# Program entry of a hybrid decoder trunk: VectorE takes all eight modulation chunks, TensorE only turns x and sums the result

## The chip, the core and the metric

One core of a Trainium2 chip runs the whole kernel. The metric is the device time of one execution in microseconds (us), the median of several runs. The engines named below are TensorE (PE in the rows; PEld is its weight load), VectorE (DVE), ScalarE (ACT), GpSimd (POOL) and SyncE (SP), which issues most transfers.

## The reference, cut to what matters

Two decoder layers, each a token mixer and a SwiGLU network, with a conditioning vector `c` that shifts, scales and gates every sub-layer. What the change touches is the very start of layer 0: the norm of `x` and the first two of the six modulation vectors.

```python
cond = jax.nn.silu(c)                                  # (1, 1024)
for l in range(DEPTH):                                 # DEPTH = 2
    mod = (cond @ w_mod[l] + b_mod[l])[:, None, :]     # w_mod[l]: (1024, 6144)
    sh1, sc1, g1, sh2, sc2, g2 = jnp.split(mod, 6, axis=-1)
    h = rms_norm(x, norm_gains[l, 0]) * (1.0 + sc1) + sh1
    y = token_mixer(h, w_in[l], ...)
    ...
```

`x` is 1024 tokens by 1024 features, all in float32.

## The kernel before

P is 128, D and S are 1024, KT is 8 (the blocks of 128 features), NT is 8 (the tiles of 128 tokens), MOD1 is 16 (the 128-wide columns of `sh1` and `sc1` together). Every engine has a program of its own, written out by hand in the order in which it runs; semaphores (`s_...`) tie them together, and an engine that waits holds up everything behind it in its own program.

At entry SyncE loads x in four transfers, then eight chunks of `w_mod` into `mod_first` (chunk k holds rows 128k to 128k+127 and the 2048 columns of `sh1` and `sc1`, 1 MB each; `s_ml[k]` tells of the landing), then the first weight slots of `w_in` into `raw`. The program up to the first big matmul has these strands:

- **The norm of x.** ScalarE sums the squares, GpSimd takes the root (L895), VectorE scales tiles 0 to 3 (L1747) and ScalarE tiles 4 to 7 (L1149).
- **The turning of x.** `first_turn(t)` on TensorE (L2605) transposes tile t in eight pieces into one of three pairs of PSUM banks; ScalarE empties it into `x_turned` (L1153). From t = 3 on a turn waits until ScalarE has emptied the pair that it reuses.
- **The modulation.** `cond @ w_mod` over the 2048 columns is split over the chunks. TensorE multiplies chunks 0 and 1 itself (L2613: 16 matmuls a chunk, each with a 128x128 weight load and one moving column, into the 16 columns of `ps[:, 0]`). VectorE multiplies chunks 2 to 7 by their scalar of `cond` and adds them up in `first_acc` (L1786 the first, L1790 the other five, 128x2048 each). At last TensorE sums `first_acc` over its partitions by 16 matmuls with a column of ones, on top of its own two chunks (L2620).
- **The first weights.** ScalarE rounds `raw` (`hi_low` L1120 and `hi` L1113) and VectorE makes the remainder (`lo_low` L1698 and `lo` L1691); SyncE refills a slot of `raw` when `lo` has freed it.
- **The join.** VectorE adds the bias to the sums (L1798, `nmod`), makes the scale and shift columns (L1768, L1769), and then ScalarE (L1160) and VectorE (L1809, L1817) make the two halves of h in `hT`, block by block, behind which TensorE starts the projections (L2665, L2667, L2580 to L2582: "the columns" below).

In TensorE's program the strands stand in this order: chunk 0, turns 0 to 2, chunk 1, turns 3 to 7, sums. In VectorE's: scale tiles 0 to 3, twelve small copies into `kept`, chunks 2 to 7, `lo_low`, `lo`, `nmod`. In ScalarE's: scale tiles 4 to 7, empty turns 0 to 7, `hi_low`, `hi`.

Of the kernel before, what the change touches and what calls it, by code (L numbers as in the profile page):

```python
# [16 lines left out]
ACT = mybir.ActivationFunctionType  # L17
ALU = mybir.AluOpType
AX = mybir.AxisListType

D = 1024
S = 1024
L = 2
P = 128
KT = D // P
NT = S // P
# [62 lines left out]
MOD1 = 2 * KT  # L89
# [90 lines left out]
def build(nc, x, c, w_mod, b_mod, gains, w_in, w_gate, b_gate, gla_norm, lam_w, diff_norm,  # L180
          rel_bias, w_out, w_gu, w_down, consts, onehot, skew, gates, acts_d, sums_d, mod_d, out):
    ctx = ExitStack()
    with ctx:
# [17 lines left out]
        mod_first = sb("mod_first", [P, KT, MOD1 * P], over="hT")  # L201
# [3 lines left out]
        F = sb("F", [P, JT * S])  # L205
        W = sb("W", [P, 5 * 1024])
        cst = sb("cst", [P, NCONST])
        ones = sb("ones", [P, P])
# [13 lines left out]
        cond = sb("cond", [P, KT])  # L222
        nmod = sb("nmod", [P, MODS])
        mhalf = sb("mhalf", [P, 32])
        st = sb("st", [P, 96])
        ast = sb("ast", [P, 56])
        ps = ctx.enter_context(nc.psum_tensor("ps", [P, 8, 512], F32))
# [11 lines left out]
        Fx, Fxt, Fv4, Fj = 0, 8192, 16384, 20480  # L239
# [197 lines left out]
        first_acc = W[:, 2432:4480]  # L437

        S_SS, S_MS, S_RS = 0, 24, 48
# [19 lines left out]
        s_rows, s_cond = sem("s_rows"), sem("s_cond")  # L459
        s_ml = [sem(f"s_ml{k}") for k in range(KT)]  # L460
        s_mfa = sem("s_mfa")
        s_xa = sem("s_xa")
# [14 lines left out]
        s_xn, s_tr, s_v, s_va = sem("s_xn"), sem("s_tr"), sem("s_v"), sem("s_va")  # L477
# [90 lines left out]
        def kn(a):  # L568
            return a.rearrange("p (k n) -> p k n", k=KT)

        x_turned = F[:, Fxt:Fxt + KT * S].rearrange("p (k s) -> p k s", k=KT)
# [535 lines left out]
        def _(act):  # L1107
# [14 lines left out]
            def pair(r):  # L1122
                return ps[:, 2 * r:2 * r + 2, :].rearrange("p a b -> p (a b)")
# [19 lines left out]
            for l in range(0, L):  # L1143
                def first_norm():

                    act.wait_ge(s_n1rs, 2)
                    for t in range(4, NT):
                        o = F[:, Fx + D * t:Fx + D * t + D]
                        nc.scalar.activation(o, o, ACT.Copy, scale=st[:, S_RS + t:S_RS + t + 1]  # L1149
                                             ).then_inc(s_xa, 1)  # L1150
                    for t in range(NT):
                        act.wait_ge(s_tr, t + 1)
                        nc.scalar.activation(x_turned[:, :, t * P:t * P + P], kn(pair(1 + t % 3)),  # L1153
                                             ACT.Copy).then_inc(s_va, 1)
                    hi_low(l)
                    hi(l, 1)
                    act.wait_ge(s_par, 2)
                    act.wait_ge(s_va, NT)
                    for k in range(KT):
                        nc.scalar.activation(hT[:, 0, k, :], x_turned[:, k, :], ACT.Identity,  # L1160
                                             scale=cur[:, P_A + k:P_A + k + 1],
                                             bias=cur[:, P_B + k:P_B + k + 1]).then_inc(s_hh, 1)
# [518 lines left out]
        def _(dve):  # L1681
            v = nc.vector
# [48 lines left out]
            def first_mean(g):  # L1731

                dve.wait_ge(s_n1ss, 4 * g + 4)
                v.tensor_scalar(st[:, S_MS + 4 * g:S_MS + 4 * g + 4],
                                st[:, S_SS + 4 * g:S_SS + 4 * g + 4],
                                1.0 / D, EPS, ALU.mult, ALU.add).then_inc(s_n1ms, 1)
# [8 lines left out]
            for t in range(4):  # L1745
                o = F[:, Fx + D * t:Fx + D * t + D]
                v.tensor_scalar(o, o, st[:, S_RS + t:S_RS + t + 1], None, ALU.mult).then_inc(s_xn, 1)  # L1747
            first_mean(1)
            dve.wait_ge(s_le, 1)
            for l in range(L):  # L1750
                o = R_REST - P_GN
# [9 lines left out]
                last = v.tensor_copy(kept[:, l, o + P_BG:o + P_BG + 2],  # L1761
                                     cols[:, 68 + 2 * l:70 + 2 * l])
# [15 lines left out]
                return v.tensor_tensor(cur[:, 24 + P_G:24 + P_G + KT], m[:, 3 * KT:4 * KT],  # L1778
                                       gains_l[:, 3 * KT:4 * KT], ALU.mult)

            def first_chunk(k):

                dve.wait_ge(s_ml[k], 16)
                if k == 2:
                    dve.wait_ge(s_cond, 1)
                    v.tensor_scalar(first_acc, mod_first[:, k, :], cond[:, k:k + 1], None, ALU.mult  # L1786
                                    ).then_inc(s_mfa, 1)
                else:
                    dve.wait_ge(s_mfa, k - 2)
                    v.scalar_tensor_tensor(first_acc, mod_first[:, k, :], cond[:, k:k + 1], first_acc,  # L1790
                                           ALU.mult, ALU.add).then_inc(s_mfa, 1)

            for k in range(2, KT):
                first_chunk(k)
            lo_low(0)
            lo(0, 1)
            dve.wait_ge(s_mfa, KT - 1)
            v.tensor_tensor(nmod[:, 0:MOD1], ps[:, 0, 0:MOD1], kept[:, 0, R_BM:R_BM + MOD1],  # L1798
                            ALU.add).then_inc(s_modv, 1)
            dve.wait_ge(s_modv, 1)  # L1800
# [3 lines left out]
            for l in range(0, L):  # L1804
# [48 lines left out]
                for i in range(4):  # L1853

                    o = Flg + 512 * i
# [716 lines left out]
        def _(pe):  # L2572
            mm = nc.tensor.matmul

            def pair(r):
                return ps[:, 2 * r:2 * r + 2, :].rearrange("p a b -> p (a b)")
# [18 lines left out]
            def first_turn(t):  # L2595

                if t < 4:
                    pe.wait_ge(s_xn, 4 + t + 1)
                else:
                    pe.wait_ge(s_xa, t - 3)  # L2600
                if t >= 3:
                    pe.wait_ge(s_va, t - 2)
                for k in range(KT):
                    o = Fx + D * t + P * k
                    last = nc.tensor.transpose(pair(1 + t % 3)[:, P * k:P * k + P], F[:, o:o + P],  # L2605
                                               ident)
                last.then_inc(s_tr, 1)

            pe.wait_ge(s_cond, 1)
            for k in range(2):  # L2610
                pe.wait_ge(s_ml[k], 16)
                for j in range(MOD1):
                    mm(ps[:, 0, j:j + 1], mod_first[:, k, j * P:j * P + P], cond[:, k:k + 1],  # L2613
                       start=(k == 0 and j == 0), stop=False, skip_group_check=True)
                for t in range(3) if k == 0 else range(3, NT):
                    first_turn(t)
            pe.wait_ge(s_ones, 1)
            pe.wait_ge(s_mfa, KT - 2)
            for j in range(MOD1):
                last = mm(ps[:, 0, j:j + 1], first_acc[:, j * P:j * P + P], ones[:, 0:1],  # L2620
                          start=False, stop=True, skip_group_check=True)
            last.then_inc(s_mfa, 1)
            pe.wait_ge(s_modv, 1)

            for l in range(0, L):
# [82 lines left out]
                for i in range(4):  # L2708
                    p, hf = i // 2, i % 2
                    last = three(ps[:, 4 + i, :], lambda z: wsp[0:2 * LOW, 0, z, p * P:p * P + P],  # L2710
                                 lambda z: gaT[:, z, hf * HALF:hf * HALF + HALF], True, True)
# [105 lines left out]
                for t in range(NT):  # L2817
# [9 lines left out]
                    for h in range(HEADS):  # L2827
                        p, b = h // 2, DK * (h % 2)
                        last = mm(ps[:, 5, h * P:h * P + P], Wke[:, p * P:p * P + P],
                                  Wqe[t % 2][h % 2][:, p * P:p * P + P], start=True, stop=True)  # L2830
# [4 lines left out]
                    for e in range(2):  # L2835
                        for h in range(HEADS):
                            p, b = h // 2, DK * (h % 2)
                            o = Fgv + 512 * t + h * DV
# [10 lines left out]
                    for h in range(HEADS):  # L2849
                        o = Fgv + 512 * t + h * DV  # L2850
# [296 lines left out]
```

## Time and profile before

| | before |
|---|---|
| median of three runs | 2398.86 us (2397.3 to 2400.42) |
| the profiled execution | 2399.79 us, of which the span of the core is 2398.0 us |
| TensorE busy | 2336.8 us, 97% of the span |
| VectorE busy | 1624.9 us, 68% |
| ScalarE busy | 979.8 us, 41% |
| GpSimd busy | 290.2 us, 12% |
| mean granted clock of TensorE | 0.991 of full speed |
| the chain of work that ended last | TensorE 86%, VectorE 7%, ScalarE 2%, transfers 1% |

The chain of work that ended last is found by walking back from the last instruction, at each step to whatever released it. Times in the views count from the start of the span. Of TensorE's clock the chip grants one of two levels, 1.2 or 2.4 GHz; the views show them as 0.50 and 1.00. The first change of level that this trace has on record is at 28.41 us; ahead of it the view prints 1.00 whatever the level was, and the level is read from the durations of equal instructions. A matmul in float32 appears as two rows of weight load and matmul, so 16 matmuls are 32 rows.

### The profile page before, as it was taken

Reading aid. Unit: us, or ns where it says so; the run is one execution under the profiler, and the core shown is the slowest. Engines: PE = TensorE matmul, PEld = TensorE weight load, DVE = VectorE, ACT = ScalarE, POOL = GpSimd, SP = SyncE. Lnnn points to the kernel's source line nnn. Section 1 sums busy time; section 2 is a strip of 40 time slices with the busy share of each in tenths; the row PEclk is TensorE's granted clock in tenths of the full one; section 3 lists DMA queues with packets and bytes.
Section 4 is the critical chain, followed back from the end, with each engine's and each line's share of the span. In section 5 each row is a group of like instructions: output and inputs, shape, how many; then the busy total and the mean of one; then the engine's idle time right before and its main releaser. Section 6 shows DMA issues by size and latency. Waiting matters only on the chain.

```text
span 2398.0 us, 30615 instructions
## 1 busy us (share of the span) xinstructions
PE 2336.8 (97%) x11394; PEld 1885.4 (79%) x11394; DVE 1624.9 (68%) x2718; ACT 979.8 (41%) x1870; POOL 290.2 (12%) x356
## 2 busy tenths in 40 slices
PE   7999999999999999999989999999999999999997
PEld 6778777788788888888768887777888888888885
DVE  6775577667877777576762556776687777655766
ACT  5312355644333333344763225555543333324453
POOL 0526300021000000220120010000200000003001
PEclk8999999999999999999999999999999999999999
DMA  7977301131555464673431111102324554227434
GB/s 287 331 248 207 101 27 27 36 123 62 155 180 174 167 202 134 177 216 97 128 122 48 36 36 45 27 27 80 114 71 167 184 198 171 82 68 237 146 105 148
DMA packets 210755, 311.29 MB, mean 130 GB/s; under 512 B 13063, under 2 KB 145080, under 8 KB 206640
## 3 DMA queue, kind: packets, MB, share of 16 engines
q1 hardware_dynamic: 182688, 205.50, 26.6%
q0 software_dynamic: 27920, 103.84, 13.1%
q8 instruction: 91, 1.49, 0.3%
q14 instruction: 56, 0.46, 0.1%
HBM read 243.48 MB, written 71.02 MB: 131 GB/s over the span
## 4 chain that ended last, share of the span: by engine, by line
PE 86%; DVE 7%; issue 2%; ACT 2%; DMA 1%; POOL 1%; SPq 0%; ACTq 0%; DVEq 0%; POOLq 0%
PE ps L3050 32%; PE ps L3089 15%; PE ps L2580 7%; PE ps L2582 7%; PE ps L2581 7%; PE ps L2930 6%; PE ps L2876 3%; PE ps L2907 3%; DVE F L1836 2%; PE ps L2895 1%; DVE ast L1929 1%; DMA F<-in_w_mod 1%; PE ps L2858 1%; PE ps L2644 1%; DVE wsp L1691 1%
## 5 line engine op out<-in xcount | busy, mean ns | idle before, releaser
L3050 PE MATMUL ps<-hT,wsp 128*128 128x512 f32 x1440 | 333.5, 389 | 2.6 <-issue 2.6
L3050 PEld LDWEIGHTS ps<-hT,wsp 128*128 128x128 f32 x1440 | 269.9, 188 | 60.0 <-issue 4.0
L2580 PE MATMUL ps<-hT,wsp 128*128 128x512 f32 (+1 forms) x744 | 310.2, 417 | 5.0 <-DVE F L2000 5.0
L2582 PE MATMUL ps<-hT,wsp 128*128 128x512 f32 (+1 forms) x744 | 292.5, 393 | 0.0
L2581 PE MATMUL ps<-hT,wsp 128*128 128x512 f32 (+1 forms) x744 | 291.4, 392 | 0.0
L3089 PE MATMUL ps<-wsp,asp 128*128 128x512 f32 x1056 | 249.7, 392 | 0.2
L3089 PEld LDWEIGHTS ps<-wsp,asp 128*128 128x128 f32 x1056 | 198.1, 188 | 44.0 <-issue 1.0
L3050 PE MATMUL ps<-tsum,wasp 128*128 128x512 f32 x960 | 226.4, 392 | 0.0
L3050 PEld LDWEIGHTS ps<-tsum,wasp 128*128 128x128 f32 x960 | 180.2, 188 | 39.5 <-DVE wasp L2376 0.3
L2580 PEld LDWEIGHTS ps<-hT,wsp 128*128 128x128 f32 x744 | 141.9, 191 | 36.3 <-issue 13.2
L2582 PEld LDWEIGHTS ps<-hT,wsp 128*128 128x128 f32 x744 | 141.4, 190 | 31.0
L2581 PEld LDWEIGHTS ps<-hT,wsp 128*128 128x128 f32 x744 | 142.3, 191 | 22.5
L895 POOL TENSOR_TENSOR st<-st,mhalf 128x1 f32<-128x1 f32 (+1 forms) x74 | 73.9, 999 | 679.0 <-DVE st L2152 328.2
L2930 PE MATMUL ps<-wo_a,hT 128*128 128x512 f32 x576 | 138.1, 392 | 0.5 <-DVE hT L2041 0.5
L2930 PEld LDWEIGHTS ps<-wo_a,hT 128*128 128x128 f32 x576 | 106.8, 188 | 22.7 <-issue 1.2
L3050 PE MATMUL ps<-tsum,wsp 128*128 128x512 f32 x480 | 115.3, 389 | 0.0
L3050 PE MATMUL ps<-hT,wa 128*128 128x512 f32 x480 | 115.3, 389 | 0.0
L2287 DVE TENSOR_TENSOR asp<-F,asp 128x512 fp32r<-128x512 f32 (+1 forms) x98 | 60.8, 625 | 75.9 <-ACT asp L1509 75.9
L1691 DVE TENSOR_TENSOR wsp<-raw,wsp 128x1024 fp32r<-128x1024 f32 (+1 forms) x56 | 68.9, 1230 | 58.8 <-ACT wsp L1113 58.1
L1113 ACT ACTIVATE wsp<-raw 128x1024 fp32r<-128x1024 f32 (+1 forms) x56 | 57.6, 1033 | 124.9 <-PE ps L2582 108.5
L1046 POOL DMA_DIRECT2D acts_d<-F x38 | 20.2, 532 | 713.1 <-DVE F L2481 624.1
L3050 PEld LDWEIGHTS ps<-tsum,wsp 128*128 128x128 f32 x480 | 90.1, 188 | 18.9
(296 smaller groups left out, 4285.2 us busy)
## 6 DMA issues: line engine op xcount, KB each, us to landing
F<-in_w_mod SPq DMA_DIRECT2D x80, 512.0 KB, 5.8
raw<-in_w_in SPq DMA_DIRECT2D x48, 512.0 KB, 3.9
raw<-in_w_gate_up SPq DMA_DIRECT2D x48, 512.0 KB, 4.8
raw<-sums_d SPq DMA_DIRECT2D x88, 256.0 KB, 3.1
F<-in_w_gate_up SPq DMA_DIRECT2D x40, 512.0 KB, 5.6
acts_d<-F POOLq DMA_DIRECT2D x38, 512.0 KB, 6.7
F<-acts_d POOLq DMA_DIRECT2D x76, 256.0 KB, 4.3
raw<-in_w_down SPq DMA_DIRECT2D x66, 256.0 KB, 4.0
```

The costliest lines, as they stand in the source:

```text
L895: nc.gpsimd.tensor_tensor(st[:, into:into + w], st[:, frm:frm + w], mhalf[:, 0:w], ALU.pow).then_inc(done, 1)
L1113: nc.scalar.activation(wsp[0:np_, r, 0, 0:w], raw[0:np_, r, 0:w], ACT.Copy).then_inc(s_hi, 1)
L1691: v.tensor_tensor(wsp[0:np_, r, 1, 0:w], raw[0:np_, r, 0:w], wsp[0:np_, r, 0, 0:w].bitcast(F32), ALU.subtract).then_inc(s_lo, 1)
L2287: v.tensor_tensor(down_a(l, a, 1), acts_of(a), down_a(l, a, 0).bitcast(F32), ALU.subtract).then_inc(s_al, 1)
L2580: mm(o, a(0), b(0), start=start, stop=False)
L2581: mm(o, a(0), b(1), start=False, stop=False)
L2582: return mm(o, a(1), b(0), start=False, stop=stop)
L2876: last = mm(score_tile(b, m)[:, c0:c0 + w], F[rows, Fq + h * S + b * P:Fq + h * S + b * P + P], F[rows, Fk[h % 2] + c0:Fk[h % 2] + c0 + w] ...
L2907: last = mm(ps[:, 7, 0:DV], F[:, Fat + P * t:Fat + P * t + P], values(h, t), start=(t == 0), stop=(t == b))
L2930: last = mm(pair(p)[:, 512 * h:512 * h + 512], stat(z, k), wgt(zz, k, h), start=k == 0 and z == 0 and zz == 0, stop=k == k_end and z == 1)
L3050: last = mm(bank(j, p), block_of(p, z)[:, k * P:k * P + P], times(p, zz, k), start=p < B_A22 and k == 0 and z == 0 and zz == 0, stop=k == ...
L3089: last = mm(o, down_a(l, s, z)[:, c0:c0 + P], down_w(w, zz), start=(ph in (D_P1, D_P2, D_P7) and k == 0 and z == 0 and zz == 0), stop=k == ...
```

## The change

TensorE no longer multiplies chunks 0 and 1, and turns the eight tiles one after the other. VectorE takes all eight chunks: chunk 0 ahead of the small copies into `kept`, chunks 1 to 7 behind them, the last one in two halves of 1024 columns. TensorE sums the first half (columns 0 to 7) when it is ready, then the second. ScalarE no longer scales its four tiles first: it empties one turned tile behind each.

```diff
@@ -1144,13 +1144,14 @@
                 def first_norm():
 
                     act.wait_ge(s_n1rs, 2)
-                    for t in range(4, NT):
-                        o = F[:, Fx + D * t:Fx + D * t + D]
-                        nc.scalar.activation(o, o, ACT.Copy, scale=st[:, S_RS + t:S_RS + t + 1]
-                                             ).then_inc(s_xa, 1)
-                    for t in range(NT):
-                        act.wait_ge(s_tr, t + 1)
-                        nc.scalar.activation(x_turned[:, :, t * P:t * P + P], kn(pair(1 + t % 3)),
+                    for t in range(4, NT + 4):
+                        if t < NT:
+                            o = F[:, Fx + D * t:Fx + D * t + D]
+                            nc.scalar.activation(o, o, ACT.Copy, scale=st[:, S_RS + t:S_RS + t + 1]
+                                                 ).then_inc(s_xa, 1)
+                        u = t - 4
+                        act.wait_ge(s_tr, u + 1)
+                        nc.scalar.activation(x_turned[:, :, u * P:u * P + P], kn(pair(1 + u % 3)),
                                              ACT.Copy).then_inc(s_va, 1)
                     hi_low(l)
                     hi(l, 1)
@@ -1746,6 +1747,22 @@
                 o = F[:, Fx + D * t:Fx + D * t + D]
                 v.tensor_scalar(o, o, st[:, S_RS + t:S_RS + t + 1], None, ALU.mult).then_inc(s_xn, 1)
             first_mean(1)
+
+            def first_chunk(k):
+
+                dve.wait_ge(s_ml[k], 16)
+                if k == 0:
+                    dve.wait_ge(s_cond, 1)
+                    v.tensor_scalar(first_acc, mod_first[:, k, :], cond[:, k:k + 1], None, ALU.mult
+                                    ).then_inc(s_mfa, 1)
+                    return
+                dve.wait_ge(s_mfa, k)
+                for a in (0, S) if k == KT - 1 else (0,):
+                    o = slice(a, a + S) if k == KT - 1 else slice(0, MOD1 * P)
+                    v.scalar_tensor_tensor(first_acc[:, o], mod_first[:, k, o], cond[:, k:k + 1],
+                                           first_acc[:, o], ALU.mult, ALU.add).then_inc(s_mfa, 1)
+
+            first_chunk(0)
             dve.wait_ge(s_le, 1)
             for l in range(L):
                 o = R_REST - P_GN
@@ -1778,23 +1795,11 @@
                 return v.tensor_tensor(cur[:, 24 + P_G:24 + P_G + KT], m[:, 3 * KT:4 * KT],
                                        gains_l[:, 3 * KT:4 * KT], ALU.mult)
 
-            def first_chunk(k):
-
-                dve.wait_ge(s_ml[k], 16)
-                if k == 2:
-                    dve.wait_ge(s_cond, 1)
-                    v.tensor_scalar(first_acc, mod_first[:, k, :], cond[:, k:k + 1], None, ALU.mult
-                                    ).then_inc(s_mfa, 1)
-                else:
-                    dve.wait_ge(s_mfa, k - 2)
-                    v.scalar_tensor_tensor(first_acc, mod_first[:, k, :], cond[:, k:k + 1], first_acc,
-                                           ALU.mult, ALU.add).then_inc(s_mfa, 1)
-
-            for k in range(2, KT):
+            for k in range(1, KT):
                 first_chunk(k)
             lo_low(0)
             lo(0, 1)
-            dve.wait_ge(s_mfa, KT - 1)
+            dve.wait_ge(s_mfa, KT + 2)
             v.tensor_tensor(nmod[:, 0:MOD1], ps[:, 0, 0:MOD1], kept[:, 0, R_BM:R_BM + MOD1],
                             ALU.add).then_inc(s_modv, 1)
             dve.wait_ge(s_modv, 1)
@@ -2606,19 +2611,14 @@
                                                ident)
                 last.then_inc(s_tr, 1)
 
-            pe.wait_ge(s_cond, 1)
-            for k in range(2):
-                pe.wait_ge(s_ml[k], 16)
-                for j in range(MOD1):
-                    mm(ps[:, 0, j:j + 1], mod_first[:, k, j * P:j * P + P], cond[:, k:k + 1],
-                       start=(k == 0 and j == 0), stop=False, skip_group_check=True)
-                for t in range(3) if k == 0 else range(3, NT):
-                    first_turn(t)
+            for t in range(NT):
+                first_turn(t)
             pe.wait_ge(s_ones, 1)
-            pe.wait_ge(s_mfa, KT - 2)
-            for j in range(MOD1):
-                last = mm(ps[:, 0, j:j + 1], first_acc[:, j * P:j * P + P], ones[:, 0:1],
-                          start=False, stop=True, skip_group_check=True)
+            for half in range(2):
+                pe.wait_ge(s_mfa, KT + half)
+                for j in range(KT * half, KT * half + KT):
+                    last = mm(ps[:, 0, j:j + 1], first_acc[:, j * P:j * P + P], ones[:, 0:1],
+                              start=j == 0, stop=True, skip_group_check=True)
             last.then_inc(s_mfa, 1)
             pe.wait_ge(s_modv, 1)
```

On TensorE, the start of the program up to the first columns, before and then after (`ps<-cst,F` is a turn of x, `ps<-cond,mod_first` a chunk, `ps<-ones,W` the sums of `first_acc`, which lies in W):

```order
L2592 MATMUL ps<-W 128x384 x4
L2613 MATMUL ps<-cond,mod_first 128x1 x16
L2605 MATMUL ps<-cst,F 128x128 x24
L2613 MATMUL ps<-cond,mod_first 128x1 x16
L2605 MATMUL ps<-cst,F 128x128 x40
L2620 MATMUL ps<-ones,W 128x1 x16
L2665 MATMUL ps<-hT,wsp 32x512
```

```order
L2597 MATMUL ps<-W 128x384 x4
L2610 MATMUL ps<-cst,F 128x128 x64
L2620 MATMUL ps<-ones,W 128x1 x16
L2665 MATMUL ps<-hT,wsp 32x512
L2667 MATMUL ps<-hT,wsp 16x512
```

The two groups of 16 matmuls on the chunks are gone, the 64 turns stand together, and the 16 sums follow them with two waits in place of one.

On VectorE, from the scaling of tiles 0 to 3 to the join, before and then after (`W<-mod_first` are the chunks, `wsp<-raw` is `lo_low` and `lo`; the copies between the first and the second `kept<-W 128x48` are left as they are):

```order
L1747 TENSOR_SCALAR F<-F,st 128x1024 x4
L1734 TENSOR_SCALAR st<-st 128x4
L1752 COPY kept<-W 128x48
L1786 TENSOR_SCALAR W<-mod_first,cond 128x2048
L1790 SCALAR_TENSOR_TENSOR W<-mod_first,cond,W 128x2048 x5
L1698 TENSOR_TENSOR wsp<-raw,wsp 128x8x16
L1691 TENSOR_TENSOR wsp<-raw,wsp 128x1024
L1798 TENSOR_TENSOR nmod<-ps,kept 128x16
```

```order
L1748 TENSOR_SCALAR F<-F,st 128x1024 x4
L1735 TENSOR_SCALAR st<-st 128x4
L1756 TENSOR_SCALAR W<-mod_first,cond 128x2048
L1769 COPY kept<-W 128x48
L1762 SCALAR_TENSOR_TENSOR W<-mod_first,cond,W 128x2048 x6
L1762 SCALAR_TENSOR_TENSOR W<-mod_first,cond,W 128x1024 x2
L1699 TENSOR_TENSOR wsp<-raw,wsp 128x8x16
L1692 TENSOR_TENSOR wsp<-raw,wsp 128x1024
L1803 TENSOR_TENSOR nmod<-ps,kept 128x16
```

The first product moves ahead of the copies, and six full chunks and two half ones stand where five full ones stood.

## Rows read from the trace of the kernel before

**Rows 1.** Timeline of TensorE, 17 to 48 us: start, duration, line, count, idle before.
```profile
18.87 6.96 PE L2613 MATMUL ps<-cond,mod_first 128*128 128x1 f32 x32 [1.51 <-DMA mod_first<-in_w_mod]
25.68 4.14 PE L2605 MATMUL ps<-cst,F 128*128 128x128 f32 x24
29.66 4.85 PE L2613 MATMUL ps<-cond,mod_first 128*128 128x1 f32 x32
34.37 6.64 PE L2605 MATMUL ps<-cst,F 128*128 128x128 f32 x40
40.85 3.63 PE L2620 MATMUL ps<-ones,W 128*128 128x1 f32 x32
...
47.83 0.61 PE L2665 MATMUL ps<-hT,wsp 128*32 128x512 f32 x1 [3.34 <-DVE hT L1817]
```

**Rows 2.** Timeline of VectorE, 17 to 45 us.
```profile
17.87 2.73 DVE L1747 TENSOR_SCALAR F<-F,st 128x1024 f32<-128x1024 f32 x4
...
20.59 0.18 DVE L1752 COPY kept<-W 128x48 f32<-128x48 f32 x1
...
21.64 0.17 DVE L1761 COPY kept<-W 128x2 f32<-128x2 f32 x1
23.79 1.29 DVE L1786 TENSOR_SCALAR W<-mod_first,cond 128x2048 f32<-128x2048 f32 x1 [1.98 <-issue]
26.21 9.80 DVE L1790 SCALAR_TENSOR_TENSOR W<-mod_first,cond,W 128x2048 f32<-128x2048 f32 x4 [1.14 <-DMA mod_first<-in_w_mod]
37.37 2.35 DVE L1790 SCALAR_TENSOR_TENSOR W<-mod_first,cond,W 128x2048 f32<-128x2048 f32 x1 [1.35 <-DMA mod_first<-in_w_mod]
...
43.33 1.22 DVE L1691 TENSOR_TENSOR wsp<-raw,wsp 128x1024 fp32r<-128x1024 f32 x1 [0.65 <-ACT wsp L1113]
44.52 0.17 DVE L1798 TENSOR_TENSOR nmod<-ps,kept 128x16 f32<-128x16 f32 x1
```

**Rows 3.** Timeline of ScalarE, 17 to 45 us.
```profile
21.82 4.26 ACT L1149 ACTIVATE F<-F,st 128x1024 f32<-128x1024 f32 x4 [1.70 <-POOL st L895]
...
39.30 2.86 ACT L1153 ACTIVATE F<-ps 128x1024 f32<-128x1024 f32 x3 [0.22 <-PE ps L2605]
...
42.23 1.07 ACT L1113 ACTIVATE wsp<-raw 128x1024 fp32r<-128x1024 f32 x1
```

**Rows 4.** The chain that ended last, 17 to 50 us: its first step.
```profile
6.94 11.79 DMA mod_first<-in_w_mod
```

**Rows 5.** The line L1836 on VectorE: ns min/median/max, first and last start.
```profile
L1836 DVE SCALAR_TENSOR_TENSOR W<-F,cond,W x42: 1277/1278/1280, 646.9 to 936.0; 128x1024 f32<-128x1024 f32 x42
```

**Rows 6.** Timeline of SyncE's transfers into raw; their times from issue to landing.
```profile
15.09 17.64 SPq L746 DMA_DIRECT2D raw<-in_w_in  x1
...
DMA to landing us min/median/max: 4.0/14.0/24.1
```

**Rows 7.** Windows: stretch, then busy time of PE to POOL, granted clock, DMA share, GB/s.
```profile
31.82:38.65 6.83, 6.83 (x34) 6.83 (x34) 5.34 (x3) 1.61 (x2) 0.00 (x0) 0.50 1.07 344
38.65:45.48 6.83, 5.83 (x54) 5.75 (x52) 3.45 (x7) 4.90 (x7) 0.00 (x0) 1.00 0.18 66
45.48:52.30 6.82, 4.47 (x11) 2.77 (x12) 6.82 (x9) 6.82 (x7) 0.00 (x0) 0.50 0.96 345
52.30:59.13 6.83, 6.83 (x31) 4.57 (x30) 6.83 (x8) 1.88 (x2) 0.00 (x0) 1.00 0.11 42
```

**Rows 8.** Weight loads of the lines L2613 and L2620: ns min/median/max, first and last start.
```profile
L2613 PEld LDWEIGHTS ps<-cond,mod_first x64: 190/333/338, 18.8 to 34.1; 128*128 128x128 f32 x64
...
L2620 PEld LDWEIGHTS ps<-ones,W x32: 190/192/192, 40.7 to 44.2; 128*128 128x128 f32 x32
```

**Rows 9.** The chain that ended last, pieces from 66 to 119 us.
```profile
67.15 0.42 ACT wsp L1113
...
96.30 8.77 DMA F<-in_w_mod
...
117.74 0.29 SPq L760
118.07 10.79 DMA F<-in_w_mod
```

**Rows 10.** Waits of TensorE, 60 to 165 us: total us, times, longest.
```profile
PE ps L2580 <- DVE F L2000: 5.0, 1, 5.0
```

## The prediction

> **What bounds the entry now.** I read the timeline of each engine over the first 48 us, then the chain that ended last over the same stretch, then the granted clock. Before the columns start at 47.83 us TensorE has no big matmul to run, so the change can be worth only what it moves that start. TensorE's own program sets it now. Its chain begins with the landing of chunk 0, issued at 6.94 and 11.79 us on the way, so at 18.73 [rows 4]. Then chunk 0 takes 6.96 us, three turns 4.14, chunk 1 4.85, five turns 6.64, the sums 3.63, with no pause from 18.87 to 44.48 (40.85 + 3.63) [rows 1]. The reader is to see that the five late turns (from 34.37) stand behind chunk 1, and so does everything that follows. ScalarE empties the last of them until 42.16 (39.30 + 2.86), rounds the first weights until 43.30, VectorE's remainder ends at 44.55, and `nmod` starts at 44.52 [rows 2, 3]. Two strands meet there within 0.1 us: TensorE's sums (44.48) and ScalarE's weights (44.55). VectorE is not the bound. It ends its last chunk at 39.72 (37.37 + 2.35), having waited for landings twice, 1.14 and 1.35 us, and before its first chunk 1.98 us more [rows 2].
>
> **What the change removes.** 64 rows of L2613, 6.96 + 4.85 = 11.8 us of TensorE [rows 1]. Turn 0 can then start when tile 0 is scaled, 17.87 + 2.73/4 = 18.6 us [rows 2], instead of 25.68.
>
> **Turns and evacuations.** ScalarE starts scaling at 21.82 and has four scalings of 4.26/4 = 1.07 us and eight evacuations of 2.86/3 = 0.95 us [rows 3], so if it never waits it is through at 21.82 + 4.26 + 7.63 = 33.7 us. A turn costs between 4.14/3 = 1.4 us and 6.64/5 = 1.3 us as a mean over both clocks [rows 1]; from the fifth evacuation on it stands now and then on the path, because turn t waits for the evacuation of t-3. I allow one more turn: ScalarE is free by 35 us, and TensorE's last turn ends by about 33.5. The next weights are rounded when `raw` has landed, at the latest 15.09 + 24.1 = 39.2 [rows 6], so ScalarE's strand ends near 39.2 + 1.07 = 40.3. It no longer sets the end. Interleaving the scalings with the evacuations is costed at nothing; the cover is the wait of ScalarE for `raw`, some 4 us.
>
> **VectorE's strand.** What it gains is 1.29 us for chunk 0 (its first product, only in another place), and one more full chunk. The chain on it has to be laid out without the landings, since it now arrives late at each. Chunk 0 starts where the copies started, at 20.6, and ends at 21.9; the copies need 21.64 + 0.17 - 20.59 = 1.22 us, so chunk 1 starts at 23.2 with a handover [rows 2]. Landings: chunk 0 at 18.73 and chunk 3 at 26.21, where VectorE waited for it, are (26.21 - 18.73)/3 = 2.5 us apiece [rows 2, 4], so chunk 1 is there at 21.2 and chunk 2 at 23.7: none holds VectorE up. Four chunks in a row took 9.80 us, of which the last is 2.35, so the spacing with the handover is (9.80 - 2.35)/3 = 2.48 us [rows 2]. Six of them, 1 to 6, bring the first half of chunk 7 to 23.2 + 6 x 2.48 = 38.1 us, after its landing at 37.37. A half is an operation of 1024 columns; the same operation of that width takes 1.28 us [rows 5], so the first half is done at 39.4 and the second, which waits for nothing new, at 40.6. Full width ended at 39.72 before. VectorE is thus some 0.9 us later than before, and it replaces the landings as the bound. Behind it the short `lo_low` and `lo` (1.22 us, [rows 2]) end near 42.1.
>
> **The sums, and the step that decides.** TensorE has to wait from about 33.5 to 39.5 for the first half. The 32 rows of sums took 3.63 us before, with weight loads of 190 to 192 ns, at granted clock 1.00; the same shape on chunk 0 took 6.96 us, with loads of 333 ns [rows 1, 7, 8]. So the sums cost 3.63 at the upper level and 6.96 at the lower. Which one? Before, they ran right behind 6.64 us of turns, during which the clock had risen (0.50 until 38.65, then 1.00). After the change they come behind an idle stretch of 6 us. In the trace an idle stretch was enough: the sums ended at 44.48, the clock fell at 45.48, while nothing ran, and was still low when the columns began at 47.83 [rows 1, 7]. Nor do matmuls of this shape bring the clock up: it was 0.50 from 31.82 on while they ran until 34.37, and rose only 4.28 us into the turns [rows 1, 7]. I take the lower level, 6.96 us. The first half occupies TensorE from 39.5 to 43.0, so the second half (ready at 40.6) has to queue behind it and splitting the chunk hides nothing more than the start. End: 39.5 + 6.96 = 46.5 us. `nmod` moves from 44.5 to 46.5: **2.0 us later**. Bounds of this term: at the upper level 39.5 + 3.63 = 43.1, 1.4 us earlier; at the lower, with VectorE off by half a microsecond, 1.5 to 2.5 later.
>
> **The columns.** They start 2.0 us later, at 49.8. Before, they ran at 0.50 for 52.30 - 47.83 = 4.47 us [rows 1, 7]; half clock costs half of that. If the rise stays at 52.30 they run low for only 2.5 us and get back 1.0; if it comes 6.8 us (the length of the low stretch before, [rows 7]) after the start, they lose 1.2. I take nothing for it and keep both ends: +1.0 to +3.2 at the start of steady work. On this the Trainium skill, "TensorE: Matmul & The Clock Gate", section "Part 1: The HAM clock gate (the "warmup" mystery)", says that the gate's watch runs freely and is not restarted by the kernel, so the point of the rise differs from run to run; by it, a rise that keeps its time of 52.30 gives +1.0 in this one execution, and on the mean over runs +2.0. The two rises in these rows, 4.28 and 4.47 us into dense work, neither confirm nor refute it.
>
> **Moved transfers.** SyncE refills `raw` when `lo` frees it, at 42.1 in place of 44.55, and behind that go the first four loads of the later modulation. That is cover only: what consumes them comes after the first columns, ScalarE at 67.15 [rows 9].
>
> **Sum.** +2.0 us on the profiled execution's 2399.79 us gives 2401.8. That execution was 0.9 above the median of 2398.86, so on the median it is 2400.9 us, a change of 0.08%. About 0.2% (4.8 us) is what a measurement of this kernel can tell from no change; my forecast is slightly slower and inside that.
>
> **Rivals.**
> - *The sums run at the upper clock.* For it: the turns, 64 in a row, would raise the clock first. Against it: the idle stretch behind them. It gives 43.1 at the join, -1.4 us: 2397.5.
> - *The delay is taken back later.* From 67 to 155 us the chain lies mostly on VectorE's products and on landings of `in_w_mod` (8.77 and 10.79 us) [rows 9], and TensorE waits 5.0 us for VectorE at its end [rows 10]; a landing that kept its own time would swallow the shift. Against it: the transfers are issued when VectorE frees a buffer (SPq L760 stands between the two in the chain), and VectorE's stretch starts from ScalarE at 67.15, which follows the columns. It gives about no change: 2398.9.
> - *The other side: slower by more than 0.2%.* The columns begin on a low clock and it stays low for one more stretch as long as that of 45.48 to 52.30. That is 6.8 us more at half speed, 3.4 us: +5.4, 2404.3. It decides once the lower level lasts 5.6 us beyond its length before (2.8 us on top of 2.0). Against it: the columns leave no pause, 6.83 of 6.83 us busy from 52.30 to 59.13 [rows 7].
> - *Faster by more than 0.2%.* The last chunk lands at 37.37; one half (1.28) twice and half of the fast sums (1.8) end at 41.7, 2.8 us ahead of now, and it needs the clock to hold through the columns besides, which gives back up to 2.2 us more: 2393.9. The idle stretch on TensorE would have to be gone for that.
>
> **How the numbers follow.** Later join, as forecast: 0.60, own range 2399.3 to 2402.6. Upper clock: 0.13. Taken back: 0.20. Longer low stretch: 0.04. Faster: 0.03. Predicted is the first, 2400.9. The range reaches down to the second rival's neighbourhood, 2397.4, and up to 2403.4, which adds 0.8 to the forecast's upper end for the spread of runs (1.5 each way around the median); it leaves out the two outer cases and about half of the upper-clock case, under 2 in 10 together. Faster by over 0.2%: 0.03; within: 0.93; slower: 0.04.
>
> **What would show it.** In the profile after: turns from 18.6 and over by about 33.5; VectorE without a pause from 20.6 to 40.6, chunk 7 starting near 38.1, not at its landing; TensorE idle for some 6 us ahead of the sums; the sums 6.9 us long with loads of 333 ns at granted clock 0.50; `nmod` near 46.5 and the first column matmul near 49.8. Loads of 190 ns in the sums, or a join before 44.5, prove the deciding step wrong; a late join with an unchanged time speaks for the second rival.

## The result

The changed kernel takes 2402.05 us in the median of 20 runs against 2398.64 for the kernel before in 20 runs on the same chip: ratio 1.0015, 95% interval 1.0009 to 1.0022, so 2.2 to 5.3 us slower, 3.6 in the middle. In three more sets of runs below the kernel before had medians between 2398.9 and 2400.0; taken together the changed kernel's median of 31 runs is 2402.0 and that of the kernel before, of 118 runs, 2399.3.

The profiled execution took 2401.87 us (span 2400.1). The timeline of TensorE in it answers to [rows 1]:

```profile
18.56 4.82 PE L2610 MATMUL ps<-cst,F 128*128 128x128 f32 x24 [1.31 <-DVE F L1748]
24.90 1.06 PE L2610 MATMUL ps<-cst,F 128*128 128x128 f32 x8 [1.51 <-ACT F L1154]
...
30.76 1.98 PE L2610 MATMUL ps<-cst,F 128*128 128x128 f32 x16 [0.89 <-ACT F L1154]
39.12 6.96 PE L2620 MATMUL ps<-ones,W 128*128 128x1 f32 x32 [6.38 <-DVE W L1762]
49.41 0.60 PE L2665 MATMUL ps<-hT,wsp 128*32 128x512 f32 x1 [3.34 <-DVE hT L1822]
```

The turns are over at 32.74, eight microseconds ahead of those before. Then TensorE waits 6.38 us for VectorE's first half, and the sums last 6.96 us where they lasted 3.63. The timeline of VectorE answers to [rows 2]:

```profile
20.48 1.28 DVE L1756 TENSOR_SCALAR W<-mod_first,cond 128x2048 f32<-128x2048 f32 x1
...
22.95 17.22 DVE L1762 SCALAR_TENSOR_TENSOR W<-mod_first,cond,W 128x2048 f32<-128x2048 f32 x8
40.08 0.29 DVE L1699 TENSOR_TENSOR wsp<-raw,wsp 128x128 fp32r<-128x128 f32 x1
40.28 1.22 DVE L1692 TENSOR_TENSOR wsp<-raw,wsp 128x1024 fp32r<-128x1024 f32 x1
46.11 0.17 DVE L1803 TENSOR_TENSOR nmod<-ps,kept 128x16 f32<-128x16 f32 x1 [4.61 <-PE ps L2620]
```

From 20.48 on VectorE never waits for a landing. Its remainder of the weights is done at 41.50, and then it waits 4.61 us for the sums: one strand alone now sets the join, 1.6 us later than before (46.11 for 44.52). The windows (busy times from PE to POOL, granted clock, DMA share, GB/s) and the line of the sums answer to [rows 7] and [rows 8]:

```profile
22.66:36.32 13.66, 5.89 (x47) 4.76 (x45) 13.10 (x9) 11.58 (x12) 0.00 (x0) 1.00 1.03 401
36.32:53.38 17.06, 10.93 (x42) 9.50 (x43) 12.28 (x16) 8.15 (x8) 0.00 (x0) 0.50 0.64 222
53.38:73.86 20.48, 19.00 (x83) 12.76 (x82) 12.53 (x15) 5.68 (x7) 1.64 (x2) 1.00 0.38 131
```

```profile
L2620 PEld LDWEIGHTS ps<-ones,W x32: 289/333/333, 39.1 to 45.7; 128*128 128x128 f32 x32
```

The clock fell at 36.32, 3.6 us into the pause behind the turns, and stayed at its lower level through all the sums and into the columns until 53.38.

How far the delay gets is read where TensorE resumes after two later waits for VectorE, near 70 and near 156 us. Near 70 it is at 71.24 for 69.86 before, 1.4 us later; near 156, before and then after:

```profile
155.82 0.77 PE L2580 MATMUL ps<-hT,wsp 128*128 128x512 f32 x1 [4.96 <-DVE F L2000]
```

```profile
156.75 0.77 PE L2585 MATMUL ps<-hT,wsp 128*128 128x512 f32 x1 [4.54 <-DVE F L2005]
```

That is 0.9 us later, and at 2360 us it is still 1.0. The rest of the 2.1 us between the two spans arises in the last 40 us. TensorE's last resumption there is 1.8 us later (2369.89 for 2368.11), and then TensorE is at the lower level once more, which it was not in the kernel before:

```profile
2371.03:2374.45 3.42, 3.42 (x10) 2.64 (x9) 2.02 (x7) 1.95 (x6) 0.00 (x0) 0.50 0.57 184
```

```profile
2366.07:2387.02 20.95, 16.63 (x73) 13.44 (x72) 13.94 (x24) 5.82 (x13) 4.98 (x9) 1.00 0.42 147
```

### The profile page after: what moved, and what is told of

It is laid out like the page before. It is cut to its first block, busy times and chain, and to the rows that moved or that the text cites. A ratio compares the mean times of both kernels' runs of the same rounds, so it can differ in the third digit from the quotient of the medians.

```text
span 2400.1 us, 30491 instructions
## 1 busy us (share of the span) xinstructions
PE 2329.6 (97%) x11330; PEld 1876.7 (78%) x11330; DVE 1629.9 (68%) x2721; ACT 979.7 (41%) x1870; POOL 291.7 (12%) x356
## 4 chain that ended last, share of the span: by engine, by line
PE 85%; DVE 8%; issue 2%; ACT 1%; DMA 1%; POOL 1%; SPq 0%; ACTq 0%; DVEq 0%; POOLq 0%
PE ps L3050 32%; PE ps L3089 15%; PE ps L2585 7%; PE ps L2587 7%; PE ps L2586 7%; PE ps L2930 6%; PE ps L2876 3%; PE ps L2907 3%; DVE F L1841 2%; PE ps L2895 1%; DVE ast L1934 1%; DMA F<-in_w_mod 1%; PE ps L2858 1%; PE ps L2644 1%; DVE W L1762 1%
```

## The experiments

Each set of runs was timed against the kernel before on the same chip.

**The changed kernel once more.** No edit.

> The changed kernel itself, once more, for a second profile and more times. Clock theory (the sums run at half clock after an idle stretch of TensorE, the rest of the loss is where the clock changes fall later): the sums again take 6.96 us with weight loads of 333 ns, nmod at 46.1 within 0.2, and if this execution differs in length from the first, the difference is in stretches at granted clock 0.50 behind the join, half a microsecond of time for each microsecond of low clock. Rival (contention: the loads are slow because VectorE, ScalarE and transfers use the memory at the same time): the same 6.96 us; a difference in length would stand in waits between engines, with the low stretches alike. Median 2 to 4 us above the kernel before by both.

Median 2401.99 us of 11 runs, ratio 1.0010 (1.0001 to 1.0019). The join repeats: sums 6.96 us, `nmod` at 46.35, with the first turn 0.25 us later too. But TensorE resumes near the end of VectorE's next long stretch at 160.03 us, where the first execution did at 156.75, although it had been at the same place at 71.2 in both:

```profile
160.03 0.77 PE L2585 MATMUL ps<-hT,wsp 128*128 128x512 f32 x1 [6.29 <-DVE F L2005]
```

This difference stands in the waits between engines, as the rival put it. It is not all: 3.3 us apart near 156, the two spans end 1.9 apart, and the second has no low stretch near 2371. Both theories gave the same time, so this run separates them only there. What differs is one VectorE product and GpSimd beside it. Timelines of the first execution, VectorE and GpSimd:

```profile
73.00 4.97 DVE L1841 SCALAR_TENSOR_TENSOR F<-F,cond 128x1024 f32<-128x1024 f32 x3
...
75.58 1.29 POOL L960 TENSOR_TENSOR F<-F 128x512 f32<-128x512 f32 x1
76.83 2.29 POOL L961 TENSOR_TENSOR F<-F 128x512 f32<-128x512 f32 x1
```

and of the second:

```profile
72.95 7.84 DVE L1841 SCALAR_TENSOR_TENSOR F<-F,cond 128x1024 f32<-128x1024 f32 x3
...
75.94 1.29 POOL L960 TENSOR_TENSOR F<-F 128x512 f32<-128x512 f32 x1
77.19 1.28 POOL L961 TENSOR_TENSOR F<-F 128x512 f32<-128x512 f32 x1
78.42 1.27 POOL L963 TENSOR_TENSOR F<-F 128x512 f32<-128x512 f32 x1
```

The three products took 4.97 us in the one and 7.84 in the other. The third starts at 75.78 in the first, behind GpSimd's first operation (75.58), and takes 2.19 us; in the second it starts at 75.72, ahead of it (75.94), and takes 5.06, while GpSimd keeps its full pace.

**TensorE kept at work ahead of the sums.**

```diff
             for t in range(NT):
                 first_turn(t)
+            pe.wait_ge(s_rx, 3)
+            for _ in range(56):
+                nc.tensor.transpose(ps[:, 1, 0:P], ident, ident)
             pe.wait_ge(s_ones, 1)
```

> As the changed kernel, with 56 idle transposes of the identity (results unused, into a PSUM bank that is free then) between the last turn and the sums, so that TensorE does not idle there. Clock theory: the sums start near 39.1, run at granted clock 1.00 with loads of 190 ns and take 3.6 us, nmod at 42.8 in place of 46.1, columns from about 46.1; median 1 to 2.5 us below the kernel before, 3 to 5 below the changed kernel. Contention rival: loads stay at 333 ns, nmod stays at 46.1, median as the changed kernel.

The timeline of TensorE, and the weight loads of the sums:

```profile
32.69 6.28 PE L2618 MATMUL ps<-cst 128*128 128x128 f32 x56
39.23 4.46 PE L2623 MATMUL ps<-ones,W 128*128 128x1 f32 x32 [0.26 <-DVE W L1762]
```

```profile
L2623 PEld LDWEIGHTS ps<-ones,W x32: 186/192/334, 39.2 to 43.3; 128*128 128x128 f32 x32
```

Median loads of 192 ns with VectorE, ScalarE and transfers at work as before: contention as the cause of the 333 ns falls. The sums take 4.46 us, not 3.6: the clock fell at 41.98, inside them, and the loads behind take up to 334 ns. `nmod` comes at 43.73 instead of 46.11 to 46.35. The median is 2399.53 us, 2.5 below the changed kernel in the same set, and level with the kernel before (1.0001, 0.9992 to 1.0010), not 1 to 2.5 below it as expected.

**The same, and the pause ahead of the columns filled too** (28 transposes more behind the sums).

> As the one with 56 idle transposes ahead of the sums, and 28 more between the sums and the columns. Clock theory: besides nmod at 42.8, the columns start at about 46.1 at granted clock 1.00, so the first group of columns takes 2.3 us in place of 4.2; another 2 us off, median 3 to 4.5 us below the kernel before, and the times lie closer together than those of the changed kernel. Contention rival: no gain over the changed kernel; if the columns are bound by VectorE's halves of h rather than by the clock, no gain over the kernel with the 56 alone.

Median 2400.31 us, 0.9995 (0.9987 to 1.0004): no more than the first filling gave, within the intervals. In the profile `nmod` stands at 43.46 and TensorE resumes near 70 at 67.78, 3.4 us ahead of the changed kernel, but near 156 at 156.32, with a third product of 4.90 us. Nearly all that was won in front was gone 90 us later.

**The pause ahead of the columns filled in the kernel before.**

```diff
             last.then_inc(s_mfa, 1)
+            pe.wait_ge(s_rx, 3)
+            for _ in range(28):
+                nc.tensor.transpose(ps[:, 1, 0:P], ident, ident)
             pe.wait_ge(s_modv, 1)
```

> The kernel before with 28 idle transposes between its sums and its columns and nothing else changed. It prices the low clock of the columns alone. Clock theory: nmod stays at 44.5, the columns start at 47.8 at granted clock 1.00, the stretch at 0.50 from 45.48 to 52.30 is gone, median 1.5 to 2.5 us below the kernel before. Rival (columns bound by VectorE): no change.

Median 2396.50 us, 0.9991 (0.9982 to 0.9999), the only kernel of the whole computation whose interval lies below the one before, and so below the changed one too. By the ratio that is 2.2 us, inside the 1.5 to 2.5 expected, by the medians 3.5. In the profile the transposes ran at 0.50 for 3.41 us, took 4.92 and held the columns back to 48.89 (1.1 us more than [rows 1]); the columns then ran at 1.00 from their first matmul:

```profile
44.85:48.26 3.41, 3.41 (x18) 3.41 (x17) 3.39 (x5) 3.39 (x3) 0.00 (x0) 0.50 0.77 232
48.26:72.15 23.89, 22.42 (x101) 15.19 (x100) 16.35 (x20) 9.10 (x11) 1.64 (x2) 1.00 0.55 195
```

They ended at 67.52 instead of 68.39, 0.9 us earlier although they began 1.1 later. That is the price of a low clock on the columns, shown apart from the change. The profiled execution is 4.2 us shorter, so most of its gain lies further on: TensorE resumes near 156 at 154.37 and leaves the lower level there after 3.4 us instead of 6.8.

**The split of the last chunk undone.**

```diff
-                for a in (0, S) if k == KT - 1 else (0,):
-                    o = slice(a, a + S) if k == KT - 1 else slice(0, MOD1 * P)
+                for a in (0,):
+                    o = slice(0, MOD1 * P)
...
-                pe.wait_ge(s_mfa, KT + half)
+                pe.wait_ge(s_mfa, KT)
```

> As the changed kernel, but the last chunk is one product of 2048 columns again and TensorE waits once for it: the split undone. Clock theory: chunk 7 runs from 37.7 to 40.05 in one piece, the sums start at 40.2 in place of 39.1, still at half clock, nmod at 47.2, 1.1 us later than with the split; median 0.5 to 1.5 us above the changed kernel. Rival (the split costs as much as it gives, two products of 1024 columns being longer than one of 2048): nmod at 46.1 to 46.5 and no difference.

In the timeline of TensorE the sums again take 6.96 us, but start at 40.75 instead of 39.12 to 39.36:

```profile
40.75 6.96 PE L2620 MATMUL ps<-ones,W 128*128 128x1 f32 x32 [7.44 <-DVE W L1762]
```

`nmod` is at 47.74, 1.4 to 1.6 us later than with the split, of which 0.3 to 0.6 stand at the first turn already. So the split does what it is for, worth about 1 us at the join. The median is 2401.32 us, 1.0014 (1.0004 to 1.0023); against the changed kernel's 1.0015 and 1.0010 the loss of 0.5 to 1.5 us that was expected is not resolved.

**ScalarE's order undone** (four scalings first, then eight evacuations).

> As the changed kernel, but ScalarE scales its four tiles first and then empties the eight turned tiles, as before: that part undone. My theory, that this part is worth nothing here because ScalarE waits for raw afterwards: ScalarE's last evacuation ends by 37 us in either order, nmod at 46.1 within 0.3, median as the changed kernel within 1 us. Rival (the order sets when TensorE falls idle, and so the clock of the sums): TensorE's last turn ends a microsecond or more at another time, and the sums differ from 6.96 us.

The timeline of ScalarE:

```profile
31.43 3.77 ACT L1153 ACTIVATE F<-ps 128x1024 f32<-128x1024 f32 x4 [0.45 <-PE ps L2609]
36.71 0.31 ACT L1120 ACTIVATE wsp<-raw 128x128 fp32r<-128x128 f32 x1 [1.50 <-DMA raw<-in_w_in]
```

The last evacuation ends at 35.20, and ScalarE waits 1.50 us more for `raw`. `nmod` stands at 46.07 and the sums take 6.96 us, although the last turn ends 1.3 us later, at 34.02: the rival's condition came true and its consequence did not. The median is 2403.08 us, 1.0 to 1.1 above the changed kernel's and so at the edge of what was expected; the ratio of 1.0015 (1.0005 to 1.0025) is the changed kernel's own. This part is worth nothing that these runs resolve, and ScalarE still waits for `raw`.

**TensorE takes chunk 0 again, ahead of all turns.**

```diff
+            pe.wait_ge(s_cond, 1)
+            pe.wait_ge(s_ml[0], 16)
+            for j in range(MOD1):
+                mm(ps[:, 0, j:j + 1], mod_first[:, 0, j * P:j * P + P], cond[:, 0:1],
+                   start=j == 0, stop=False, skip_group_check=True)
             for t in range(NT):
                 first_turn(t)
...
```

In VectorE's program, not shown, chunk 0 is gone and chunk 1 is the first product.

> TensorE takes chunk 0 again, ahead of all turns, VectorE chunks 1 to 7 with the last in halves, the rest as in the changed kernel; no idle work anywhere. Clock theory: TensorE turns x until about 36.5, falls idle for about 2 us only, and runs the sums at granted clock 1.00; VectorE reaches the last chunk at its landing (37.4), the sums start at 38.8 and end at 42.4, nmod 2 us earlier than before, median 1.5 to 3 us below the kernel before. Contention rival: loads of 333 ns, sums of 6.96 us, nmod at 45.7, median 1 to 2 us above the kernel before.

The timeline of TensorE:

```profile
34.71 1.98 PE L2609 MATMUL ps<-cst,F 128*128 128x128 f32 x16 [0.89 <-ACT F L1154]
37.91 4.87 PE L2624 MATMUL ps<-ones,W 128*128 128x1 f32 x32 [1.21 <-DVE W L1762]
```

A pause of 1.21 us does not bring the clock down: the sums start at the upper level, lose it at 40.20, and `nmod` is at 42.81, 1.7 us ahead of [rows 2]. The early join was forecast (at 42.4), the fall of the clock inside the sums was not. Nor was the time: median 2400.88 us, 1.0011 (1.0002 to 1.0020), slower. TensorE resumes near 70 at 68.09 (69.86 before) but near 156 at 155.47 (155.82 before): nearly all of the lead was lost in VectorE's stretch, there with a short third product. This execution took 2399.78 us, level with the profiled one before (2399.79), so the slower median stays unexplained.

**That one with the columns' pause filled.**

> As the one in which TensorE takes chunk 0 first, and 28 idle transposes between the sums and the columns. Clock theory: nmod at 42.4 and columns from 45.8 at granted clock 1.00, median 3.5 to 5 us below the kernel before, the best of all. Rival (columns bound by VectorE): no gain over the one without them.

Median 2398.98 us, 1.0004 (0.9995 to 1.0014), not the best of all: the transposes met a clock that had fallen at 39.01, took 5.90 us and held the columns back to 49.47.

**GpSimd held back in the kernel before.**

```diff
                 if l == 0:
+                    pool.wait_ge(s_mod, 3)
                     sums_make(0)
```

> The kernel before with one wait more: GpSimd starts its first sums of w_down only when VectorE's second accumulating product of the later modulation is done, so always just behind the start of the third. Nothing near the join changes. Order theory (whether GpSimd's first operation starts before or after VectorE's third product decides that product's length, 2.1 or 5 us, and with it how late TensorE resumes near 156 us): the third product takes 4.9 to 5.1 us, TensorE resumes 88.5 to 91 us after it resumed near 70 (86.0 in the kernel before), median 2 to 4 us above the kernel before. Rival (the order is a mere companion; late transfers of w_mod set the stretch): 85 to 87 us and no change of the median.

This one missed its aim: in the profile GpSimd starts at 74.05 and the third product at 74.06, so GpSimd was still ahead, by a hair, and the product took 2.34 us. Median 2398.29 us, 1.0001 (0.9991 to 1.0011). It neither proves nor refutes the order theory.

**GpSimd's first sum ahead of its load of the bias, in the kernel before with the columns' pause filled.**

```diff
                     sums_load(1)
+                    sums_make(0)
                 pool.wait_ge(s_pe, l * SLOTS + N_WG + 1 + CREDIT)
...
                 if l == 0:
-                    sums_make(0)
                     sums_make(1)
```

> The kernel before with the 28 idle transposes between sums and columns, and GpSimd's first sum ahead of its load of the bias, so that it starts when its data has landed (66 us) and not when TensorE lets the load go. Order theory: the first sum is done by about 71 us, beside a VectorE that waits, the third product no longer stands beside its first operation, no run of the slow order; median 1 to 3 us below the kernel with the transposes alone. Rival: the second sum collides with the products in its place, and nothing is gained.

Median 2401.99 us, 1.0019 (1.0010 to 1.0028): slower than the kernel with the filled pause by 0.0028, some 6.7 us, over two sets. The rival was right that the second sum collides in the first one's place, and more was lost than it said. VectorE and GpSimd:

```profile
71.91 10.08 DVE L1836 SCALAR_TENSOR_TENSOR F<-F,cond 128x1024 f32<-128x1024 f32 x3
...
74.89 1.30 POOL L960 TENSOR_TENSOR F<-F 128x512 f32<-128x512 f32 x1
76.13 1.30 POOL L961 TENSOR_TENSOR F<-F 128x512 f32<-128x512 f32 x1
```

The first of these products now takes 2.11 us, and the second starts at 74.13, 0.76 us ahead of GpSimd, and takes 5.63. All 11 times lie between 2400.7 and 2404.2. Here a long product behind which GpSimd starts was brought about by an edit, but not the third, and the edit moved other work too.

**The arithmetic of GpSimd's first five sums cut to 8 of 512 columns**, in both kernels; the result then lacks these sums.

```diff
+                    w = 8 if k < SUMS_AHEAD else HALF
-                    b11, b12, b21, b22 = [sums_in(k)[:, HALF * i:HALF * i + HALF] for i in range(4)]
+                    b11, b12, b21, b22 = [sums_in(k)[:, HALF * i:HALF * i + w] for i in range(4)]
```

> The changed kernel with the arithmetic of GpSimd's first five sums cut to 8 of 512 columns (they are left out of the result; transfers and semaphores stay). Order theory: no product of VectorE near 70 to 140 us is long any more, the stretch behind the resumption near 70 us no longer has two lengths, and the times lie within 4 us. Against the like cut of the kernel before only the direct loss is left, 1 to 2 us. Rival (something else adds the loss beyond the join): 3 to 4 us above that one.

> The kernel before with the same cut of GpSimd's first five sums (left out of the result). Order theory: products of 1.3 us, a shorter stretch up to 156 us, times within 4 us, 1 to 2 us below the changed kernel with this cut. Rival: 3 to 4 us below it.

The changed kernel with the cut: 2396.80 us, 0.9991 (0.9981 to 1.0000); the kernel before with it: 2393.92 us, 0.9980 (0.9972 to 0.9989). Against the same kernels with the sums whole that is some 5 us less each, so GpSimd's arithmetic costs several microseconds in either. The three products take 4.06 us there. Between the two stand 2.9 us (0.0011 by the ratios, 2.6), between what the theories asked for, with intervals too wide to choose; and the times still spread over 5 and 6 us, more than the 4 expected. The profiles show where the rest comes from in this pair: TensorE resumes near 70 us 2.5 us later than in the kernel before with the same cut, near 153 only 1.4 later, and so on up to 1180 us; then the distance grows, and the spans end 4.2 apart. Between 1190 and 1260 us the changed kernel works through one low stretch more, 1248.44 to 1251.86, across which the distance grows from 2.0 to 3.6. So the loss beyond the join does not come from the collision alone.

## Why the prediction was right, point by point

The table puts its steps beside the profile after (us from the start of the span):

| step | forecast | measured |
|---|---|---|
| turns over | 33.5 | 32.74 |
| chunk 7 starts on VectorE | 38.1 | 37.69 |
| sums start | 39.5 | 39.12 |
| sums last | 6.96 | 6.96 |
| `nmod` | 46.5 | 46.11 |
| columns start | 49.8 | 49.41 |
| end, profiled | 2401.8 | 2401.87 |

- **The deciding step, the sums at the lower clock, was right and is shown.** Keeping TensorE at work up to the sums brought the loads from 333 to 192 ns and the join from 46.1 to 43.7; shortening the pause to 1.21 us by giving it chunk 0 did the like. The rival that memory contention slows the loads falls. With the pause filled, the sums began at the upper level, as the upper-clock rival had it, but the clock fell inside them: `nmod` came at 43.7 instead of 43.1, and the median was level with the kernel before instead of 1.4 us below it.
- **VectorE as the new bound was right.** It ran from 20.48 to 40.17 without a wait. The estimate for chunk 7 was 0.4 us late: 0.1 at the first product, 0.15 in the handovers behind chunk 0 and the copies, and the rest in a spacing of 2.46 us a chunk instead of 2.48.
- **The edits costed at nothing.** ScalarE's order left the join where it was. The earlier transfers no run tested apart.
- **The columns.** They ran low for 3.97 us instead of 4.47 and gave back a quarter of a microsecond; the bounds held it. In four traces of the changed kernel and its like (first, second, split undone, ScalarE's order undone) the rise came 3.97, 3.20, 3.24 and 5.54 us after the columns began. The Trainium skill, "TensorE: Matmul & The Clock Gate", section "Part 1: The HAM clock gate (the "warmup" mystery)", has it that the gate's watch is not restarted by the kernel and that the point of the rise varies from run to run; these four traces agree.
- **The size was low, and the profiled end is luck.** The term "2.0 us later" at the join holds: over five traces with the old entry `nmod` lies at 43.8 to 44.6 and over four with the new one at 46.0 to 46.4, 1.8 us apart in the mean, and where TensorE resumes near 70 us the distance is 2.0 (69.4 over three traces with the old pause, 71.4 over four). The times say 3.6, or 2.7 over all sets together. The step that was mis-sized is the one that carried the shift unchanged from the join to the end. In the profiled pair it is 1.6 us at the join, 1.4 near 70, 0.9 near 156, and 2.1 at the end, behind a longer wait and another low stretch; that 2401.87 meets the forecast 2401.8 is this sum, not the forecast one. The 0.2% that the prediction named as what can be told from no change was too wide: 20 runs of each told 0.15%.
- **What VectorE's stretch does.** In eleven traces with GpSimd's work whole and in its old place, GpSimd's first operation started ahead of VectorE's third product in eight; the product took 2.1 to 2.3 us and TensorE resumed 85.4 to 87.8 us after its resumption near 70. In three it started behind (the second trace of the changed kernel, the split undone, both pauses filled); the product took 4.9 to 5.1 us and the stretch 88.5 to 91.1. Which of the two it is goes with TensorE's clock. The third product starts 4.5 us after TensorE's resumption in every one of the eleven. GpSimd waits for a count of TensorE's work, and TensorE runs into a fall of its clock there. In the three long traces the fall came 2.1 to 2.3 us after the resumption and GpSimd started 4.6 to 4.8 us after it; in the seven short ones without an added wait of GpSimd the fall came 2.6 to 3.6 us after, and GpSimd started at 4.1 to 4.3.
- **What stays open.** 13 of the 31 times of the changed kernel lie above 2403 us and 6 of 118 of the kernel before. That these are the executions with the long third product is not shown: it stands in one of two profiled executions of the changed kernel, at a mean granted clock of 0.990, and single times have no trace. But each has its mean granted clock on record, and all nine executions of the changed kernel at 0.988 are among the 13. By an estimate from these means, 0.002 of 2400 us lost at half clock are some 10 us more at the lower level, which could cost up to 5 us. So more low stretches behind the entry are a rival for most of the long times, and no profile caught such an execution. About 2 us of the loss are settled. For the remaining one or so the two pairs of profiles show later low stretches (near 2371 us, and near 1250 with the sums cut); whether the change brings them about is open, for one near 2370 also stands in kernels with the other entry and is missing in the second trace of the changed kernel.
- **The rival "taken back later"** happened in part in two pairs of profiles: of 1.4 us near 70 us 0.9 were left near 156, and with the sums cut 1.4 of 2.5. In the second trace of the changed kernel the delay grew there, and the medians show nothing taken back. The same stretch swallowed a lead too: the kernel with TensorE on chunk 0 first lost 1.4 of its 1.8 us there.

## What to carry to other kernels

Taking work off an engine that waits anyway can make its next work slower: count what a pause does to TensorE's clock before moving its small matmuls elsewhere, and look for the granted clock of the stretch behind the pause, not of the pause. A shift of a few microseconds at the entry is not carried unchanged to the end: read from two or three traces whether a later stretch in which two engines collide has one length or two, and where later stretches at the lower clock fall. When a gain is smaller than such a spread, judge it at the join in the trace and not by the median.

## What the runs showed that I had not expected

- VectorE's product with two inputs in memory, 1.3 us alone, takes 2.1 to 2.3 us when GpSimd's operation had begun first and 4.9 to 5.1 when it began 0.05 to 0.22 us before GpSimd, which then runs three operations of 1.3 us one behind the other. The Trainium skill's "SBUF — State Buffer", section "SBUF: two separate sides", has it that whichever of the two starts first keeps the shared port for its whole instruction; these traces agree that one blocks the other, but the product that started first was the one held up.
- The clock rose behind transposes alone (at 22.66 in the changed kernel, where TensorE had run nothing but turns since 18.56), and it fell while 32 rows of one-column matmuls ran: at 41.98 and 40.20 in two kernels whose sums began at the upper level.
